# Roots issued earlier on ScalarE in a two-layer decoder kernel, and a half's last statistic placed behind the next products

**Profile.** One profiled execution on the slowest core, in us unless ns is written; L12 is line 12 of the kernel. 1 busy time (PEld: TensorE's weight loads), 2 busy tenths in 40 slices (PEclk: granted clock), 3 DMA queues, 4 the chain that ended last, 5 costly groups with the idle time before them and its releaser, 6 DMA issues.

```text
span 2240.3 us, 35917 instructions; the slowest of 8 cores (2227.2 to 2240.3 us)
## 1 busy us (share of the span) xinstructions
PE 2056.6 (92%) x11533; PEld 983.1 (44%) x11533; DVE 1160.6 (52%) x1903; ACT 1113.6 (50%) x1685; POOL 802.0 (36%) x818
## 2 busy tenths in 40 slices
PE   4779999999999989999999978898998999999997
PEld 1334444444444434444444444455554444444443
DVE  2455545451377731996154345645363776158823
ACT  3545656664455543444332364566786555334432
POOL 3324444441234320553131135453464433035411
PEclk9899999999999999999999989899999999999998
DMA  9223030324214453244523323122121344434642
GB/s 275 63 29 49 11 48 11 48 42 72 76 38 86 76 91 59 49 85 72 105 40 48 48 34 49 30 36 38 29 39 28 68 76 76 81 79 74 128 79 87
DMA packets 61986, 142.81 MB, mean 64 GB/s; under 512 B 3952, under 2 KB 18544, under 8 KB 61808
## 3 DMA queue, kind: packets, MB, share of 16 engines
q0 software_dynamic: 43584, 106.05, 29.3%
q1 hardware_dynamic: 18224, 34.47, 4.9%
HBM read 238.16 MB, written 8.39 MB: 110 GB/s over the span
## 4 chain that ended last, share of the span: by engine, by line
PE 75%; DVE 9%; issue 6%; DMA 4%; ACT 3%; POOL 2%; SPq 1%; DVEq 0%; ACTq 0%; POOLq 0%
PE psum L1036 21%; PE psum L1049 12%; PE psum L1778 5%; PE psum L728 5%; PE psum L437 5%; PE psum L411 4%; PE psum L424 4%; PE psum L1555 3%; PE psum L1766 3%; PE psum L1808 3%; PE psum L1544 2%; DMA wd<-w_down 2%; DVE of L1888 2%; DVE of L1885 1%; PE psum L984 1%
## 5 line engine op out<-in xcount | busy, mean ns | idle before, releaser
L1036 PE MATMUL psum<-xnh,wu 128*128 128x512 bf16 x2816 | 613.3, 380 | 7.6 <-DMA wu<-w_up 5.7
L1036 PEld LDWEIGHTS psum<-xnh,wu 128*128 128x128 bf16 x2816 | 275.3, 98 | 344.5 <-issue 17.5
L1862 ACT ACTIVATE pT<-psum 128x1024 bf16<-128x1024 f32 (+1 forms) x288 | 267.3, 978 | 134.3 <-PE psum L1766 131.7
L964 POOL TENSOR_TENSOR mT<-sgf,acc 128x1024 bf16<-128x1024 bf16 x88 | 192.9, 2192 | 314.4 <-DVE acc L1230 314.4
L1049 PE MATMUL psum<-mT,wd 128*128 128x512 bf16 x1320 | 296.7, 381 | 3.8 <-DMA wd<-w_down 3.8
L1128 ACT ACTIVATE acc<-psum,small 128x1022 f32<-128x1022 f32 (+1 forms) x176 | 210.1, 1202 | 101.9 <-PE psum L1036 76.0
L1227 DVE SCALAR_TENSOR_TENSOR acc<-psum,small,acc 128x1023 f32<-128x1023 f32 x176 | 225.6, 1282 | 65.7 <-ACT acc L1128 56.3
L1230 DVE SCALAR_TENSOR_TENSOR acc<-psum,small,acc 128x1022 f32<-128x1022 f32 x176 | 225.6, 1282 | 18.4
L1778 PE MATMUL psum<-vaug,pT 128*128 128x129 bf16 x2112 | 186.2, 230 | 32.4 <-DVE of L1888 17.4
L1049 PEld LDWEIGHTS psum<-mT,wd 128*128 128x128 bf16 x1320 | 129.4, 98 | 162.5 <-issue 11.3
L1778 PEld LDWEIGHTS psum<-vaug,pT 128*128 128x128 bf16 x2112 | 134.5, 102 | 99.2 <-issue 88.4
(11 more groups left out here) (202 smaller groups left out, 2721.4 us busy)
## 6 DMA issues: line engine op xcount, KB each, us to landing
wu<-w_up POOLq DMA_DIRECT2D x88, 512.0 KB, 5.6
wd<-w_down POOLq DMA_DIRECT2D x30, 704.0 KB, 7.2
x<-xT SPq DMA_DIRECT2D x4, 2048.0 KB, 19.3
xs<-xT SPq DMA_DIRECT2D x4, 2048.0 KB, 11.0
ring<-b_w_q_blocks POOLq DMA_DIRECT2D x32, 256.0 KB, 3.8
ring<-b_w_out_blocks POOLq DMA_DIRECT2D x27, 256.0 KB, 3.9
wvg<-a_w_in POOLq DMA_DIRECT2D x6, 1024.0 KB, 12.2
ring<-w_k_blocks POOLq DMA_DIRECT2D x16, 256.0 KB, 4.2
```

The source lines that it names most:

```text
L964: pool.tensor_tensor(out=self.mT[:, fc, :], in0=self.sgf[fc % 2], in1=self.acc[fc % 2][1], op=ALU.mult).then_inc(*self.m.inc((hf, fc)))
L1036: m = pe.matmul(PS(bb + rr), lhsT=self.wu[ws][:, kc, j * 128:(j + 1) * 128], rhs=self.xnv(rr)[:, kc, :], start=(kc == 0), stop=(kc == 7))
L1862: act.activation(out=pT[s % 3][:, :, w:512], in_=psum[:, s % 2 * 1024:s % 2 * 1024 + 1024].rearrange("p (a b) -> p a b", a=2)[:, :, w:512] ...
```

**Timings so far.**

| what | value |
|---|---|
| median of 3 runs | 2243.76 us |
| the profiled execution: its own time / its span | 2241.96 us / 2240.3 us |
| TensorE busy | 2056.6 us (92%) |
| VectorE busy | 1160.6 us (52%) |
| ScalarE busy | 1113.6 us (50%) |
| GpSimd busy | 802.0 us (36%) |
| spans of the 8 cores | 2227.2 to 2240.3 us |
| mean granted TensorE clock of the cores | 0.970 to 0.977 |
| chain that ended last | PE 75%, DVE 9%, issue 6%, DMA 4%, ACT 3% |

**Computes.**

```python
def rms_norm(x, g):  return x * rsqrt(mean(x * x) + EPS) * g
def retention(xn):   # 4 heads, 16 chunks of 128 tokens, rotary, a decaying state; silu gate; w_out
def conv_ffn(xn):    # up-projection, causal depthwise convolution of width 3, silu(g) * u, w_down
# layer 0
x = x + rms_norm(retention(rms_norm(x)));  x = x + rms_norm(conv_ffn(rms_norm(x)))
k, v = rms_norm(x) @ w_kv
# layer 1
x = x + rms_norm(diff_attention(rms_norm(x), k, v));  x = x + rms_norm(conv_ffn(rms_norm(x)))
```

**Change tried.** In head 0, roots 2 and 3 are issued ahead of the square of the chunk's output and the copies of the state, and root 3 gets a buffer of its own, so that it no longer waits until range 2 is normed. In the ConvFFNs, the first pre-norm's root is issued after square 1 of the next range instead of after square 3 (that is, one down-projection group earlier), and the second one in group 8 instead of 9. The last sum of a half's post-norm is issued behind the first 8 matmuls of half 1, or behind those of Bp.

```diff
--- before.py
+++ after.py
@@ -162,6 +162,11 @@
     wv_f = buf("wv_f", BIG + 32 * KB, [8, 512], F32)
     wg_f = buf("wg_f", X1, [8, 512], F32)
     rstd_a = misc("rstd_a", [512], F32)
+    rstd_a3 = buf("rstd_a3", O + 118 * KB, [512], F32)
+
+    def root_at(r):
+        return rstd_a3 if r == 3 else rstd_a
+
     xs = xr
     yT = [buf(f"yT{r}", BIG + r * 16 * KB, [16, 512], BF16) for r in range(NR)]
 
@@ -519,12 +524,12 @@
 
         def root(r):
             act.wait_ge(a_stat.sem, a_stat[r, 7])
-            if r > 0:
+            if 0 < r < 3:
                 act.wait_ge(a_xn.sem, a_xn[r - 1, 7])
             act.preload_act_table_set("natural_log_exp_and_others")
-            act.activation(out=rstd_a, in_=PS(2 if r else 7), func=AF.Ln, bias=epsb, scale=1.0).then_inc(*a_ln.inc(r))
+            act.activation(out=root_at(r), in_=PS(2 if r else 7), func=AF.Ln, bias=epsb, scale=1.0).then_inc(*a_ln.inc(r))
             act.wait_ge(a_ln.sem, a_ln[r])
-            act.activation(out=rstd_a, in_=rstd_a, func=AF.Exp, scale=-0.5).then_inc(*a_rs.inc(r))
+            act.activation(out=root_at(r), in_=root_at(r), func=AF.Exp, scale=-0.5).then_inc(*a_rs.inc(r))
             if r > 0:
                 act.preload_act_table_set("silu_and_others")
 
@@ -594,6 +599,8 @@
                 silu(i + 1)
             if r is not None:
                 square(r, 6)
+            if i in (4, 5):
+                root(STAT_AT[i])
             act.wait_ge(a_o.sem, a_o[i])
             if i > 0:
                 act.wait_ge(a_ms.sem, a_ms[i - 1])
@@ -606,8 +613,6 @@
             for w, j in first + second:
                 if j == 3:
                     cast_q(w)
-            if i in (4, 5):
-                root(STAT_AT[i])
         act.wait_ge(a_tr.sem, a_tr["last"])
         yT_out(63)
 
@@ -620,7 +625,7 @@
                     dve.wait_ge(a_cast_a.sem, a_cast_a["g", 1])
             for c in range(c0, c1):
                 dve.scalar_tensor_tensor(out=xn_r[r][:, c, :], in0=xs[r][:, c, :], scalar=gain(0, c),
-                                         in1=rstd_a, op0=ALU.mult, op1=ALU.mult).then_inc(*a_xn.inc((r, c)))
+                                         in1=root_at(r), op0=ALU.mult, op1=ALU.mult).then_inc(*a_xn.inc((r, c)))
 
         def rot(u, j):
             r = u % 4
@@ -1035,6 +1040,8 @@
                                     pe.wait_ge(self.xn.sem, self.xn[hf * 2 + rr, kc])
                                 m = pe.matmul(PS(bb + rr), lhsT=self.wu[ws][:, kc, j * 128:(j + 1) * 128], rhs=self.xnv(rr)[:, kc, :],
                                               start=(kc == 0), stop=(kc == 7))
+                            if (hf, fc, j, rr) == (1, 0, 0, 0):
+                                self.pe_down_stats(pe, 0, 15)
                             if (hf, fc, j, rr) == (0, 0, 0, 0):
                                 if self.first:
                                     c3_pe_stat(pe, 7)
@@ -1076,7 +1083,8 @@
                         pe.wait_ge(self.sq.sem, self.sq["d", hf, d5, r5])
                     down(i, range(22)).then_inc(*self.dn.inc((hf, dc, rr)))
                     self.pe_down_stats(pe, hf, i - 1)
-                self.pe_down_stats(pe, hf, 15)
+            if self.first:
+                self.pe_down_stats(pe, 1, 15)
 
         def act_sq(self, act, key, src):
             i = self.sqk.index(key)
@@ -1146,16 +1154,16 @@
                     if hf == 0:
                         for r, c in self.pre_after(i):
                             self.act_sq(act, (r, c), xr[r][:, c, :])
-                            if (r, c) == (3, 3):
+                            if (r, c) == (3, 1):
                                 self.act_rstd(act, 2)
-                    if hf == 0 and i == 9:
+                    if hf == 0 and i == 8:
                         self.act_rstd(act, 3)
                     if hf == 1 and not self.first:
                         for key in self.next_after(i):
                             self.act_sq(act, key, xr[key[1]][:, key[2], :])
-                            if key == ("n", 1, 3):
+                            if key == ("n", 1, 1):
                                 self.act_next(act, 0)
-                        if i == 9:
+                        if i == 8:
                             self.act_next(act, 1)
                     if self.first and (hf, i) == (1, 12):
                         self.act_post(act, 1, 0)
@@ -1554,6 +1562,8 @@
                     src = xnq[0] if kind == "q" else F0.xnv(r) if r < 2 else xnb[r]
                     m = pe.matmul(PS(pbank(key)), lhsT=slot[:, kc, :], rhs=src[:, kc, :], start=(kc == 0), stop=(kc == 7))
             m.then_inc(*b_mm.inc(key))
+            if i == 0:
+                F0.pe_down_stats(pe, 1, 15)
             if key == ("v", 2, 1):
                 stats(2)
             if key == ("v", 4, 1):
```

**Predicted.** Where the change acts, TensorE was taken to set the pace, standing idle until a Ln on ScalarE frees a sum's bank. The terms 6 + 11 + 1.5 gave 18.5 us less: 2225.5 us, range 2218 to 2235.

**After the run.** The kernel now needs 0.98% less time.

The changed kernel takes 2223.26 us (median of its five runs), the kernel before 2243.86 us beside it: 20.6 us less, a ratio of 0.9902 with a 95% interval of 0.9887 to 0.9916, which is 22.0 us. Its profiled execution took 2223.26 us, with spans of 2213.9 to 2221.5 us.

The account below looks back on a forecast made before the run.

Parts of the forecast that it names:

- ConvFFNs, forecast 11 us: ConvFFNs: issuing the first pre-norm's root one group earlier removes TensorE's waits and slow-clock time behind them, 11 us in sum.
- all three waits of 2.9 us: ConvFFNs: TensorE's three waits for the first pre-norm's root, 2.9 us each, all go: 8.8 us.
- weight loads leave enough time: ConvFFNs: weight loads for the later groups keep some 11 us for landing; the one seen there took 9.7.
- that clock at two places with 2.6 us: ConvFFNs: after the second and third wait the next matmuls ran at the slow clock, another 2.6 us together.
- Head 0, forecast 6 us: Head 0: earlier roots shorten TensorE's waits of 4.20 and 6.21 us and restore part of the matmul pace: 6 us.
- the sums for range 3 end some 3 us earlier: Head 0: root 2 skips a square and two state copies, about 2 us; sums then end some 3 us earlier.
- TensorE's second wait: Head 0: the 6.21 us before range 2's first projection shrink to what VectorE needs for that range's norm.
- part of the clock comes back: Head 0: after both stalls 8 matmuls took 3.08 and 3.27 us, full pace 0.22 each; part comes back, no separate size.
- The delay of the outputs: Slower case: head 0's roots push outputs and state copies onto TensorE's path (7.8 us), weight loads return ConvFFN waits: about 2251 us.
- about that much slack: Head 0: each root, 3.9 us, delays the chunk's output and state copies, which have about that much slack.
- Last sums, forecast 1.5 us from one place and nothing from two: Between F0 and Bp first products fill TensorE's wait for a square, 1.5 us; at the two half boundaries nothing is gained.

**Why the prediction was right, and where its sizes were off.**

The forecast was 2225.5 us, 18.5 us less (18.5 us off 2243.76 are 2225.3); measured were 2223.26 us and 20.6 us less. The main cause is the root of the first pre-norm in the ConvFFNs, which ScalarE now computes one down-projection group earlier, so that TensorE no longer waits 2.9 us for its Ln to free the bank. With the ConvFFNs' roots alone put back the kernel took 2236.36 us, 0.9953 of the kernel before where the change gives 0.9902, and in the traces (means of the 8 cores) they account for 12.1 of the 21.0 us that the touched steps give together.

**ConvFFNs, forecast 11 us, measured 12.1.** The forecast said that all three waits of 2.9 us go, and that weight loads leave enough time. Both held. The step from ScalarE's copy of down-projection group 5 to that of group 6 is 5.40 us on all cores at all three places after the change, against 8.48 to 10.20 us in the two traces of before; no load took the waits' place. Three times 3.08 us are the wait and TensorE's restart behind it (9.2 us), the other 2.8 us the slow clock. The forecast had put that clock at two places with 2.6 us, from one core; it occurred at all three, in 27 of 48 cases (8 cores, 3 places, 2 traces). That the size came out so close is in part luck: the core looked at had the slow clock at two places of three. The forecast's own terms, 8.8 and 2.6 us, make 11.4 us, which it rounded down to 11. Nothing measurable came from the second pre-norm's root: from group 6 to group 15 the time is the same before and after.

**Head 0, forecast 6 us, measured 7.4.** The gain is the time between VectorE's mask multiplies of chunks 4 and 7, mean of the cores. The forecast was that root 2, ahead of the state copies, lets the sums for range 3 end some 3 us earlier, and that TensorE's second wait, before range 2's first projection, shrinks to what VectorE's norm needs. In the main this held. Counted from chunk 4's mask multiply, the sums ended 2.8 us earlier (2.2 us on core 7). The wait before them went from 4.20 to 2.44 us; GpSimd's last squares, which the forecast named as what sets their end then, were done 1.5 us before it. The second wait went from 6.21 to 2.2 us, and the projection's last matmul now waits for VectorE's last normed block. The two waits are 5.8 us of the gain. TensorE's busy time also fell by 2.4 us (28.2 to 25.7), which is the clock, and 0.8 us were lost again in other short waits; the forecast had said that part of the clock comes back, without a figure, so how far this part was mis-sized can't be told. The granted clock on core 7 from 97 to 127 us rose from 0.83 to 0.94. The stretch on core 7 before the change; behind the length stand busy us (and instructions) of PE, PE's weight loads, DVE, ACT and POOL, then the granted clock, the DMA share and GB/s:

```profile
97.00:127.00 30.00, 19.53 (x90) 8.70 (x91) 13.24 (x22) 18.44 (x30) 8.74 (x12) 0.83 0.54 71
```

And the same stretch after it, in which TensorE got through 114 matmuls instead of 90:

```profile
97.00:127.00 30.00, 24.05 (x114) 10.70 (x115) 16.14 (x27) 20.79 (x35) 12.19 (x16) 0.94 0.46 71
```

What the forecast did not say is that the two halves of the edit need each other. With the separate buffer alone the chunks 4 to 7 were 1.1 us shorter than before, with the new order alone 2.0 us, with both 7.4 us. The buffer alone leaves both roots behind the state copies, so both waits are 4.2 us and the 8 matmuls behind either run slowly (3.57 us on core 7). The order alone lets ScalarE wait 4.31 us for range 2's norm in front of root 3, and the output's square waits with it; TensorE's second wait stays at 6.21 us.

**The delay of the outputs, feared as the way to a slower kernel.** The roots' 3.9 us (two table loads of 1.28 us, Ln, Exp) do now stand ahead of the output's square, but TensorE has sums or a projection and a value product to do before it reads the output. The forecast said that the outputs have about that much slack; it was a little less. For chunk 5's output TensorE waits 0.26 us on every core, and for chunk 4's 0.90 us on the five cores that got through this stretch at the full clock, where it waited for neither before. So of what the clock gives back there a part is waited away. Core 2 after the change:

```profile
107.84 0.38 PE L450 MATMUL psum<-cmat,ybf 128*128 128x128 bf16 x4 [0.90 <-DVE ybf L692]
...
117.67 0.38 PE L450 MATMUL psum<-cmat,ybf 128*128 128x128 bf16 x4 [0.26 <-DVE ybf L692]
```

With head 0 put back as it was the kernel took 2231.35 us, 0.9934 of the kernel before where the change gives 0.9902: 7.2 us more, as much as the 7.1 us in its trace. No loss of this gain later on is seen, to the 3 or 4 us that each ratio is good for.

**Last sums, forecast 1.5 us from one place and nothing from two.** Between F0 and the projections the way to the first exponential is 1.5 us shorter (131.9 to 130.4). At the half boundaries the time from the last copy of half 0 to an early silu of half 1 is the same to 0.01 us, 122.47 and 35.61 us, with the sums moved or not. TensorE gains 1.5 us there by starting the next half at once, but ScalarE's two roots of the post-norm start as before, 1.06 and 2.38 us behind the last copy of F0's half 0, and VectorE's chain with them. TensorE waits for VectorE: 0.75, 0.49 and 0.23 us instead of 0.23 us on core 7. With all three sums put back the kernel took 2226.95 us, whose interval is too wide to tell 1.5 us from nothing; that the 1.5 us last to the end is likely from the traces and not settled.

**The range, 2218 to 2235 us,** held the time. Against the 21.0 us of the steps the sum came out 2.5 us too small, 1.4 us of it in head 0 and 1.1 us in the ConvFFNs. Of the latter some 0.4 us are the rounding, 0.4 us TensorE's restart behind each wait and 0.2 us the clock.

On the slow clock, the Trainium skill ("TensorE: Matmul & The Clock Gate", section "What's actually happening") says that the gate has two rates only, 1.2 and 2.4 GHz. The traces agree: matmuls of 512 columns start 0.216 or 0.427 us apart, so that 8 of them span 1.89 or, behind the waits of 4.2 us with the buffer alone, 3.57 us. The 3.08 us behind the first wait of before lie between because the first ones still ran at the fast pace.

**What to carry to other kernels.**

Where a root or copy on one engine frees a PSUM bank that TensorE needs next, ask which queue position it has, not what it costs: here 12 us lay in a root issued one group too late at three places, while ScalarE was half idle. When an operation is moved up, check in the same step whether it shares a buffer with a reader further down; alone, the move then waits in front of everything behind it, and 2.0 us instead of 7.4 came out. Filling a gap with products from the next stage pays only if TensorE also bounds that stage; look for its next wait, since a chain on other engines that starts at the old time took the head start back in full at both half boundaries here.

**What the runs showed of the hardware.**

The price of one and the same wait had two sizes. In the two traces of before, the step from group 5 to 6 was 8.5 us in 21 of 48 cases and 9.8 to 10.2 us in 27, while TensorE's idle time before the sum was the same 2.92 to 3.02 us in all 48. The difference, up to 1.7 us, is time at the slow clock: with the ConvFFNs' roots put back, 22 matmuls behind such a wait on core 7 span 6.60 us at one place and 4.91 us at another. Which one a core got changed from one execution to the next; F0's half 0 on core 7 took 8.48 us in one trace of before and 9.83 us in the other.

A switch of ScalarE's table cost 1.28 us and no more: before the change the state copies end at 102.20 us, the load starts at 102.21 and the Ln at 103.51. The timeline of head 0 before the change, around the load, whose own row stands ahead of the prediction:

```profile
100.98 1.22 ACT L604 CAST Sb<-Sf 128x512 bf16<-128x512 f32 x2
...
103.51 0.69 ACT L525 ACTIVATE rstd_a<-psum,small 128x512 f32<-128x512 f32 x1
```

The Trainium skill ("ScalarE: Activation LUTs", section "What ACT_TABLE_LOAD costs") gives 1283 ns for the load, which the trace confirms, and a drain of about 1380 ns with every switch, 2.66 us in all; these rows show no such drain, and by that figure a root in head 0, with its two switches, would have taken an estimated 6.6 us instead of 3.9.
